# Eight extra identity products on TensorE around the routing of a mixture of experts

### What is the reference?

```python
def _hier_moe(h, w_group, b_group, w_router, b_router, w1, w3, w2):
    ...
    g_logits = (t @ w_group).astype(f32) + b_group.astype(f32)
    g_sel = jnp.argmax(g_logits, axis=-1)
    e_logits = ((t @ w_router).astype(f32) + b_router.astype(f32)).reshape(n_tok, N_GROUPS, EXP_PER_GROUP)
    e_prob = jax.nn.softmax(e_logits[rows, g_sel], axis=-1)
    top_p, top_i = lax.top_k(e_prob, TOP_K)
    ...
    def expert_block(args):
        xb, e = args
        hid = jax.nn.silu(xb @ w1[e]) * (xb @ w3[e])
        return hid @ w2[e]
    ...
```

### What was edited?

TensorE multiplies the identity `ident` (128x128) with the first 512 columns of the table `rc`, in float32, into `pa[4]`, a PSUM buffer that is not read again: three times behind the last logits, ahead of the counting products, and five times at the end of TensorE's part of the block.

```diff
                 rows_turned_3(3)
                 logits(3)
 
+                def keep_running(n):
+                    for _ in range(n):
+                        nc.tensor.matmul(pa[4][:], ident[:], rc[:, 0:BW], start=True, stop=True)
+
+                keep_running(3)
+
                 for b, (lo, hi) in enumerate(PLACED):
                     pe.wait_ge(r_hot, b + 2)
                     for t in range(lo, hi):
@@ -919,6 +925,7 @@
                     last = nc.tensor.matmul(pa[2][:, 0:EXPERTS], at_slot[:, ch * T + t, :], hot_id[:, ch, t, :],
                                             start=(i == 0), stop=(i == 2 * T - 1))
                 last.then_inc(r_it, 1)
+                keep_running(5)
```

### What does the profiler show before the change?

One profiled execution on the slowest core, in us unless ns is written; L12 is line 12 of the kernel. 1 busy time (PEld: TensorE's weight loads), 2 busy tenths in 40 slices (PEclk: granted clock), 3 DMA queues, 4 the chain that ended last, 5 costly groups with the idle time before them and its releaser, 6 DMA issues. The chain is left out here.

```text
span 1348.1 us, 15474 instructions
## 1 busy us (share of the span) xinstructions
PE 1211.8 (90%) x6094; PEld 804.3 (60%) x6094; DVE 533.9 (40%) x980; ACT 406.0 (30%) x675; POOL 94.8 (7%) x126
## 2 busy tenths in 40 slices
PE   6999999999999999999999895999877897877784
PEld 5887877686778787888887674333333333333331
DVE  5324454567767348745445656201010010000014
ACT  5234443344542442244234421112111111111112
POOL 2000000000000000000000002211111111111100
PEclk9999999999999999999999995999999999999997
DMA  7222212212112222343423645899999999999995
GB/s 274 98 90 80 97 64 103 95 63 65 45 71 95 94 70 94 117 157 100 146 84 125 262 191 210 312 410 411 410 417 415 412 401 413 417 415 415 412 402 206
DMA packets 49435, 295.25 MB, mean 219 GB/s; under 512 B 8710, under 2 KB 8982, under 8 KB 20052
## 3 DMA queue, kind: packets, MB, share of 16 engines
q1 hardware_dynamic: 40340, 273.48, 51.9%
q0 software_dynamic: 8448, 18.69, 4.1%
q10 hardware_dynamic: 576, 2.10, 0.4%
HBM read 290.21 MB, written 12.93 MB: 225 GB/s over the span
## 5 line engine op out<-in xcount | busy, mean ns | idle before, releaser
L1825 PE MATMUL e_u<-w_raw,xT 128*64 128x512 f32 x1056 | 242.0, 604 | 56.3 <-DMA w_raw<-in_w 53.4
L1825 PEld LDWEIGHTS e_u<-w_raw,xT 128*64 128x64 f32 x1056 | 80.9, 139 | 212.7 <-issue 209.1
L2164 DVE SCALAR_TENSOR_TENSOR tn<-tn,e_u 64x512 f32<-64x512 f32 x33 | 22.4, 679 | 421.6 <-ACT tn L2065 421.6
L280 DVE TENSOR_TENSOR s_lo<-s_raw,s_hi 128x2048 fp32r<-128x2048 f32 (+1 forms) x68 | 138.5, 2037 | 56.4 <-ACT s_hi L275 55.7
L275 ACT CAST s_hi<-s_raw 128x2048 fp32r<-128x2048 f32 (+1 forms) x68 | 115.9, 1704 | 111.4 <-PE pz L594 41.1
L1835 PE MATMUL e_y<-w_raw,hidT 128*64 128x512 f32 x528 | 120.6, 598 | 15.4 <-ACT hidT L2060 15.4
L562 PE MATMUL pz<-hT_hi,s_hi 128*128 128x512 f32 x288 | 116.4, 404 | 0.0
L562 PE MATMUL pz<-hT_hi,s_lo 128*128 128x512 f32 x288 | 112.7, 391 | 0.0
L562 PE MATMUL pz<-hT_lo,s_hi 128*128 128x512 f32 x288 | 112.6, 391 | 0.0
L2055 ACT COPY xT<-e_x 128x512 f32<-128x512 f32 x33 | 19.3, 585 | 301.2 <-PE e_x L1810 301.2
L578 PE MATMUL pz<-hT_hi,s_hi 128*128 128x512 f32 x256 | 102.3, 400 | 0.5
(11 more groups left out here) (378 smaller groups left out, 1881.6 us busy)
## 6 DMA issues: line engine op xcount, KB each, us to landing
w_raw<-in_w SPq DMA_DIRECT2D x192, 1024.0 KB, 27.9
s_raw<-in_w_mix SPq DMA_DIRECT2D x30, 1024.0 KB, 4.9
s_raw<-in_w_gb SPq DMA_DIRECT2D x32, 768.0 KB, 4.3
s_raw<-in_w_out_pieces SPq DMA_DIRECT2D x4, 1024.0 KB, 4.8
w_raw<-ys_scratch SPq DMA_DIRECT2D x8, 512.0 KB, 7.1
x_sb<-in_x SPq DMA_DIRECT2D x4, 512.0 KB, 5.0
rel_bias<-in_rel_tiles POOLq DMA_DIRECT2D x8, 256.0 KB, 3.1
decay<-in_decay POOLq DMA_DIRECT2D x8, 256.0 KB, 4.4
```

The costliest lines, as they stand in the source:

```text
L280: nc.vector.tensor_tensor(w_lo[n % 2][:, 0:w], w_raw[n % 2][:, 0:w], w_hi[n % 2][:, 0:w].bitcast(F32), ALU.subtract).then_inc(w_split, 1)
L1825: m = nc.tensor.matmul(ps_u[o][lo:lo + FIRST, :], xT[b][:, k * FIRST:(k + 1) * FIRST], raw[j][:, kk * FF:(kk + 1) * FF], start=k == 0, sto ...
L2164: nc.vector.scalar_tensor_tensor(tn[:], tn[:], 1.0, ps_u[b][0:FIRST, :], ALU.add, ALU.mult).then_inc(s_hm, 1)
```

### What were the times without the change?

| | before |
|---|---|
| time, median of 3 runs | 1350.91 us (1350.77 to 1352.23) |
| the profiled execution's own time | 1349.68 us |
| its span | 1348.1 us |
| TensorE busy | 1211.8 us, 90% |
| mean granted clock of TensorE | 0.979 |
| HBM bytes moved in slices 27 to 39 of 40 | 401 to 418 GB/s |
| the chain that ended last, largest share | SyncE's issue of weight loads (L198), 22% |

### Faster or slower?

Change in run time: +0.15%.

The kernel with the eight products takes 1352.88 us in the median of 20 runs (1350.3 to 1355.06), the kernel before 1350.96 us in 20 runs beside it (1347.7 to 1354.14). The ratio is 1.0015, with a 95% interval of 1.0008 to 1.0022: 1.9 us slower, at least 1.1 and at most 3.0.

What follows compares the result with a forecast made beforehand. It took the serial chain to the start of the expert-weight stream, then full DMA engines, as the bound; delay up to 2.7 us, less 0.3 and at most 0.3, was summed as about +1.7: 1352.6 us, range 1350.6 to 1355.2.

Steps and rivals of the forecast that it cites:

- the time moves by what the start of the weights' stream moves: Between last routing logits and first expert, a serial chain ends in SyncE's weight stream; its start sets the time, nothing removed.
- priced the three products at up to 1.8 us each: Ahead of the first counting products: clock already 0.50, so up to 1.8 us each, 5.3 us together.
- 2.6 us of slack: First counting products done at 822.0, VectorE reads their sums only at 824.56: 2.6 us of room.
- a delay of 1 to 2.7 us: At VectorE's read of the counts: up to 2.7 us late, about 1 us if the clock rises midway.
- faster products afterwards: TensorE's products after the three run faster and give back some 0.3 us.
- the five products fit roughly into the wait for the block's end: End of TensorE's part of the block: five products, 4.5 us at full clock, roughly fit its wait.
- at half clock they were to hold it back by another 4 us: Block's end: the five products at half clock would delay it by another 4 us.
- the first expert's faster products: First expert at full clock: about 2.6 us to gain, at most 0.3 counted, since the first load follows the job table's store.
- Its sum of 1.7 us: Whole kernel: the forecast's total of its delays and gains, about +1.7 us, giving 1352.6 us.

### Why was the prediction right?

It forecast 1352.6 us, 1.7 us more than before; 1352.88 was measured, ratio 1.0015 (1.0008 to 1.0022).

The main cause: three 512-column float32 products were put ahead of the products that count the places. They took 5.13 us, nearly all of it at half clock, and VectorE, which needs the counts, waited 1.82 us for them where it had waited for nothing. The job table and the first load of the stream of expert weights came 1.82 us later, and that stream keeps the DMA engines full until about 1300 us. The three alone bring back that wait (1.83 us) and the late first load (1.87 us); without them, the five alone give a ratio of 0.9999 (0.9987 to 1.0011) and a first load at its old place; nine ahead make the wait 6.28 us and the time 3.2 to 7.4 us longer.

- The prediction said that the time moves by what the start of the weights' stream moves. With the five alone, the three alone, nine ahead and twelve behind, the first load came 0.0, 1.9, 6.2 and 4.7 us later, and the interval of each time holds that delay (that of the three alone holds no loss as well). Between 860 and 1000 us the DMA share is 1.01 in the trace before and in the one after, at 412 and 413 GB/s, so a late start is not caught up. The Trainium skill, page "DMA: Bandwidth & Descriptors", section "Specifications", puts the fabric's ceiling at 435 GB/s; these rows lie 5% below it.
- It priced the three products at up to 1.8 us each, 5.3 together (three times 1.8 is 5.4), because the clock had already fallen. They took 5.13. The clock rose at about 823.2, when nearly all of them were through: they paid for the warm clock themselves.
- It counted 2.6 us of slack between the first counts and VectorE's read, and so a delay of 1 to 2.7 us; faster products afterwards were to give back 0.3. Measured: 1.82, and what came back was more, but only in the counts. The counting products ran almost wholly at full clock now, so the last of the first counts ended 4.26 us later by the start of the work behind the logits (5.70 us after it instead of 1.44), 0.87 less than the 5.13 of the three. From 4.26 the 2.6 of slack leave 1.7, and VectorE starts 0.11 us behind the last count. Behind VectorE's read nothing came back: from there to its first use of the lists it takes 4.20 us, and it took 4.19 before. The clock had fallen again at about 826.5, ahead of the last of these products.
- It had the five products fit roughly into the wait for the block's end, at 4.5 us and full clock; at half clock they were to hold it back by another 4 us. They took 7.06, most of it at half clock, and still fitted, with about 0.4 us to spare: VectorE's gap between the blocks is 6.54 us, 6.52 before. So that they cost nothing was right, but for another reason than the clock: the room was about 7.5 us. Wholly at half clock five would take some 8.6 us (an estimate from 5.13 for three) and hold the block by about 1 us, not 4. With twelve there instead, the gap grew to 11.24 us.
- It gave the first expert's faster products at most 0.3 us of worth, since the first load also waits for the job table. They went from 9.69 to 8.78 us and were worth nothing: from VectorE's start of the second block to the first load it takes 8.60 us before, 8.63 with the change, and 8.61 to 8.68 in the other variants, whose first expert takes 8.78 to 9.68 us. The third load does wait for these products and left 1.98 us behind the first instead of 2.97, but the engines had work from the first two: in the 20 us behind the first load 6.73 MB moved with the change and 6.72 before (6.50 to 6.75 in the six traces).
- Its sum of 1.7 us lies 0.1 from the 1.82 of the trace, and that is in part luck. Its terms as they stand (1 to 2.7, less 0.3, less at most 0.3) leave 0.4 to 2.4 us, and it does not say how they come to 1.7; two of them were mis-sized, the 0.3 that was 0.87 and the at most 0.3 that was nothing.

### What carries over to other kernels?

Filler work meant to keep an engine's clock up is priced at the clock that is granted when it starts, and it belongs only where the engine's wait is longer than that price on every path that leaves the engine: here TensorE had 2.6 us before VectorE needed the counts, and 5.13 us were put there. Before warming an engine, look for what the stage behind it waits for; here the first weight load came 8.6 us into the block whether the first expert took 8.8 or 9.7 us. For a change of a tenth of a per cent, measure one stretch of the trace from an event ahead of the change to an event behind it: it showed 1.8 us in one trace of each kernel, where the spans differed by 0.8 us and the times needed 20 runs.

### What was not expected of the hardware?

The granted clock did not hold over the block's end, and it fell while dense work had already begun again. With the change TensorE ended the five products at 835.36 and started the first expert's at 839.72, with eight short transposes in between, and the clock fell at about 840.2. With the five alone it fell at about 839.7, 3.8 us after the products' end. So what the five had brought was lost, and the first expert's own time depends on when the clock rises again: 9.68 us with the five alone, where it rose 5.3 us after these products began (granted clock 0.86 from 846 to 848), and 8.99 us with the three alone, which have no product behind, where it rose 3.9 us after (0.54 from 842 to 844).

The same instructions meet different clocks from run to run elsewhere too. The eight last records of TensorE near the end of the program take 5.61 us in the profiled execution before, 6.54 with the change and 6.61 with the five alone, whose time is that of before (6.18 with the three alone, 5.41 with nine ahead, 6.23 with twelve behind):

```profile
1336.19 6.54 PE L2052 MATMUL e_u<-w_raw,weight_diag 128*128 128x512 f32 x8 [13.21 <-DMA w_raw<-ys_scratch]
```

They come behind 13.21 us of idle time, and the granted clock from 1336 to 1346 is 0.79 before, 0.67 with the change and 0.56 with the five alone. Whether the change itself makes a slow end more frequent was not measured: there is one profile of each kernel.
